# Short matmuls without use on TensorE: ahead of x, within three layer norms, ahead of each layer's first products

## The chip, the cores and the metric

One core of a Trainium2 chip runs one program. The metric is the device time of one execution in microseconds (us): 4072.93 us is the median of three runs of the kernel before (4071.39 to 4079.72). "Level" below is the granted clock of TensorE, of which the profile shows two: 1.00 (2.4 GHz) and 0.50 (1.2 GHz).

## The reference, cut to what matters

The program computes a first block (a layer norm over 528 tokens, a 31-tap convolution, an RWKV-7 recurrence, gates, and a gated feed-forward with a layer norm on either side of it), then a second block of two layers (two kinds of attention, a gated MLP, 16 experts). What bears on the change:

```python
h = layer_norm(jnp.concatenate([meta, x], axis=1), ln_in_g, ln_in_b)     # norm 0
for l in range(DEPTH):                                                   # DEPTH = 1
    p = h @ w_in[l]
    ...
    h = layer_norm(ALPHA * h + y @ w_o[l], ln1_g[l], ln1_b[l])           # norm 1
    h = layer_norm(ALPHA * h + conv_gated_mlp(h, ffn_up[l], ffn_dw[l], ffn_down[l]),
                   ln2_g[l], ln2_b[l])                                   # norm 2
...
for i in range(DEPTH_2):                                                 # DEPTH_2 = 2
    h = modulate(rmsnorm(x, g_norm1[i]), sh1, sc1)
    hc = modulate(rmsnorm(xc, g_norm1[i]), sh1c, sc1c)
    ka, va, kb, vb, qa, qb, u, v, gates = _split(h @ w_in[i], KV_SIZES + Q_SIZES)
```

All of it is in float32. The added matmuls write to PSUM and nothing reads what they write.

## The kernel before, in words

Channels lie on the 128 partitions and tokens along the free axis; the 1024 channels are KT = 8 tiles. All tensors live in one SBUF arena and one PSUM tensor of 8 banks. Each engine has its own program, written out in order, and the engines meet by semaphores; nothing reorders them, so the order on an engine is the order of the code. SyncE issues the loads of weights into two ring slots as TensorE gives them free.

The start: SyncE loads constants, the meta tokens and x (2 MB). TensorE waits for `const_in` and `x_in`, and turns x tile by tile (L2819 for 128 tokens at a time, L2820 for the 16 meta tokens). ScalarE copies each turned tile out of PSUM (L3168, L3169), and VectorE adds the tiles up as they come (L765, L768). Then six blocks of parameters are turned (L2824).

A layer norm (`ln_pe`, `ln_act`, `ln_dve`) is a chain over four engines. TensorE makes the mean by a product with a matrix of 1/1024 (L698). VectorE subtracts it from the 8 tiles (L730), ScalarE squares each (L754), and TensorE adds the squares up (L713): four matmuls for each tile that stand side by side in the array, each 32 columns of weights wide. There are two buffers for squares, so ScalarE may be two tiles ahead. ScalarE takes the root (L756), VectorE inverts it (L736), TensorE spreads it over the partitions (L718), VectorE multiplies the 8 tiles (L741), and ScalarE applies gain and offset (L3176 in norm 0, L3378 in norm 1). Each tile that comes out releases some of the first products with it (`first_products`, L522), which run tile by tile for several column groups at once. All further products of a stage are of a seven-product scheme (L563).

Norm 2 has the mean and square sums of the context between its own (L812, L829 to L845), and after it the norms of the second block's first layer (L821). At the start of a second-block layer TensorE spreads the inverse root (L1164), VectorE multiplies (L2029), ScalarE modulates (L1610), and first products follow (L522).

The changed lines are in `ln_pe`, in the TensorE program of the first block and in that of a layer. `keep_busy` takes `ident`, the 128x128 identity, as weights and as data. `ASC` is a stretch of the arena that VectorE sets to zero at the start (L3498, semaphore `ada_zero`).

Of the kernel before, what the change touches and what calls it, by code (L numbers as in the profile page):

```python
# [13 lines left out]
P = 128  # L14
D = 1024
KT = D // P
N_META = 16
SEQ = 512
T1 = N_META + SEQ
C1 = T1 // 2  # L20
KEPT = N_META - 2
# [179 lines left out]
def build(nc, I, out):  # L201
# [3 lines left out]
    def S(name):  # L205
        if name not in sems:
            sems[name] = nc.alloc_semaphore(name)
        return sems[name]

    A = ctx.enter_context(nc.sbuf_tensor("arena", [P, 53200], F32))  # L210
    PS = ctx.enter_context(nc.psum_tensor("psum", [P, 8, BANK], F32))

    def sb(off, n, p0=0, p1=P):
        return A[p0:p1, off:off + n]
# [18 lines left out]
    ident, ones_d, ones_h, mean_h = (sb(o, P) for o in (IDN, OND, BON, BOM))  # L233
# [282 lines left out]
    def first_product(pe, p, half, k, x, cn, tokens, fresh):  # L516

        w = slot[p.q][:, 0:p.kt * p.cols].rearrange("p (k n) -> p k n", k=p.kt)[:, half * p.kt // 2 + k, p.c:p.c + p.width]
        tile = x(half, 0)
        tile = tile[k] if isinstance(tile, list) else tile[:, k, :]  # L520
        loaded, moved = (w, tile) if tokens is None else (tile[:, tokens * P:tokens * P + P], w)
        return pe.matmul(PS[:, seven_banks(p)[half], 0:cn], loaded, moved, start=fresh, stop=k == p.kt // 2 - 1)  # L522

    def first_products(pe, group, x, first):

        h = group[0][0].kt // 2
        for p, cn, tokens in group:
            pe.wait_ge(S(f"w_in{p.q}"), p.landed)
        pe.wait_ge(S("acc_free"), FREE0 + group[0][0].tile - 1)
        for half in range(2):  # L530
            for k in range(h):
                pe.wait_ge(*first(half * h + k))
                for n, (p, cn, tokens) in enumerate(group):
                    if n and half and k == h - 1:
                        continue
                    mm = first_product(pe, p, half, k, x, cn, tokens, k == 0)
                    if n == 0 and k == h - 1:
                        mm.then_inc(S("sv_pe"), 1)
# [136 lines left out]
    def at(off, n, p0=0, p1=P):  # L675
        return A[p0:p1, off:off + n] if isinstance(off, int) else A[p0:p1, ds(off, n)]
# [9 lines left out]
    def stat(b, t):  # L686
        return PS[:, b:b + 2, 0:t // 2]

    def ln_pe(pe, x, t, pre, center=True, total=None, between=None):
        n = ln_n["pe"]  # L690
        ln_n["pe"] += 1
        for sem, v in pre:
            pe.wait_ge(sem, v)
        c = t // 2
        if total:
            pe.wait_ge(S("ln_total"), total[1])
            for h in range(2):
                mm = pe.matmul(PS[:, 4 + h, 0:c], ones_d, at(total[0] + h * c, c), start=True, stop=True)  # L698
            mm.then_inc(S("ln_sum"), 1)
        elif center:  # L700
            for h in range(2):
                for k in range(KT):
                    mm = pe.matmul(PS[:, 4 + h, 0:c], ones_d, at(x(k) + h * c, c), start=(k == 0), stop=(k == KT - 1))
            mm.then_inc(S("ln_sum"), 1)
        else:
            pe.nop().then_inc(S("ln_sum"), 1)
        if between:
            between()
        f = t // 4
        for k in range(KT):  # L710
            pe.wait_ge(S("ln_sq"), n * KT + k + 1)
            for q in range(4):
                mm = pe.matmul(PS[32 * q:32 * q + 32, 6, 0:f], ones_d[:, 0:32], at(LNB[0] + k % 2 * t + q * f, f),  # L713
                               start=(k == 0), stop=(k == KT - 1))
            mm.then_inc(S("ln_sq_used"), 1)
        pe.wait_ge(S("ln_rstd"), n + 1)
        for q in range(4):
            mm = pe.matmul(PS[:, 6 + q // 2, q % 2 * f:q % 2 * f + f], ident[:, 32 * q:32 * q + 1].to_broadcast([P, P]),  # L718
                           at(LNB[1], f), start=True, stop=True)
        mm.then_inc(S("ln_spread"), 1)  # L720

    def ln_dve(dve, step, x, xn, t, center=True, pre=()):
        n = ln_n["dve"]
        ln_n["dve"] += 1
        for sem, v in pre:
            dve.wait_ge(sem, v)
        if center:
            dve.wait_ge(S("ln_sum"), n + 1)
            for k in range(KT):
                nc.vector.tensor_tensor(halves(at(xn(k), t)), halves(at(x(k), t)), stat(4, t), ALU.subtract)\  # L730
                    .then_inc(S("ln_cent"), 1)
        else:
            dve.nop().then_inc(S("ln_cent"), KT)
        rstd = at(LNB[1], t // 4)
        dve.wait_ge(S("ln_sd"), n + 1)
        nc.vector.reciprocal(rstd, rstd).then_inc(S("ln_rstd"), 1)  # L736
        dve.wait_ge(S("ln_spread"), n + 1)
        dve.wait_ge(S("ln_cent"), (n + 1) * KT)
        for k in range(KT):
            src = xn(k) if center else x(k)  # L740
            nc.vector.tensor_tensor(halves(at(xn(k), t)), halves(at(src, t)), stat(6, t), ALU.mult).then_inc(S("ln_norm"), 1)  # L741
# [29 lines left out]
    def ln_tile(n):  # L771
        return lambda k: (S("ln_out"), n * KT + k + 1)
# [5 lines left out]
    total, base = {}, {}  # L778
# [97 lines left out]
    def layer(l):  # L876
# [282 lines left out]
        def _(pe):  # L1159
# [3 lines left out]
            for q in range(4):  # L1163
                mm = pe.matmul(PS[:, SPREAD, q * P:q * P + P], ident[:, 32 * q:32 * q + 1].to_broadcast([P, P]),  # L1164
                               at(RMS_X, P), start=True, stop=True)
            mm.then_inc(S("ln_xspread"), 1)
            first_products(pe, chase, h7, ln_tile(n_out))
            for n, p in enumerate(v7):
                seven_products(pe, p, of_slab(KR), h7, early_q, 2 * P, near_set, tokens=n, started=p in begun, ahead=ahead_of(p))
# [224 lines left out]
            for n in range(len(tok)):  # L1394
                h, c = n // (len(tok) // 2) * HD, n % (len(tok) // 2) * P
                mm = pe.matmul(PS[:, 6 + h // HD, c // 4:c // 4 + WIDE], at(LGT + c, P, h, h + HD), at(PICKR, WIDE, h, h + HD),
                               start=True, stop=True)
# [10 lines left out]
            for n in range(len(kinds)):  # L1408
                for m, o in enumerate((IDF, GTF)):
                    mm = pe.matmul(PS[:, 4, (2 * n + m) * N_EXP:(2 * n + m + 1) * N_EXP], at(o, P), at(SEL + n * N_EXP, N_EXP),  # L1410
                                   start=True, stop=True)
# [1098 lines left out]
    hk = lambda k: H + k * HP + 1  # L2510
# [4 lines left out]
    hk_from = lambda t: lambda k: hk(k) + t  # L2515
    LN1_T = TW + 2
# [10 lines left out]
    ADA_W, ASC, AMT = [BNS, B_], TMP + 2688, TMP + 2944  # L2527
# [137 lines left out]
    total_of = lambda n: (SUMS[n], (KT - 1) * (n + 1))  # L2665
# [143 lines left out]
    @block.tensor  # L2809
    def _(pe):  # L2810
        pe.nop().then_inc(S("acc_full"), FULL0)
        pe.wait_ge(S("const_in"), 16)
        pe.wait_ge(S("x_in"), 32)
        for k in range(KT):
# [8 lines left out]
        for t in range(n_par):  # L2823
            tr = pe.transpose(PS[:, t // 4, t % 4 * P:t % 4 * P + P], sb(PST + t * P, P), ident)  # L2824
        tr.then_inc(S("rows_turned"), 1)
        ln_pe(pe, hk, T1, [(S("x_taken"), 2 * KT)], total=total_of(0))
        first_products(pe, glu_chase, glu_x, ln_tile(0))
        for n, p in enumerate((*glu_a7, *glu_g7)):
            seven_products(pe, p, glu_sums, glu_x, glu_t, C1, lambda i: (S("glu_t"), i), started=n < N_CHASE, ahead=glu_ahead(n))
# [306 lines left out]
        for n, p in enumerate(w_o7):  # L3136
            seven_products(pe, p, proj_sums, w_o_x, w_o_t, CW, tile_sums_ready("w_o_t"),
                           first=None if n else lambda k: (S("merged"), proj_order.index(k) + 1))
        ln_pe(pe, hk_from(KEPT - 2), LN1_T, [(S("res1"), KT)], total=total_of(1))
        first_products(pe, up_chase, up_x, ln_tile(1))  # L3140
        for m, p in enumerate(ffn7):
            seven_products(pe, p, up_sums, up_x, up_t, CW, 0, started=m < N_CHASE, ahead=up_ahead(m))
# [9 lines left out]
        def ctx_mean(k):  # L3152
            rms_mean(pe, CTX_BANK, CSQ[k], CTX, k, "ln_csq", "ln_csum")

        for k in range(5):
            ctx_mean(k)
        ln_pe(pe, hk_from(N_META), SEQ, [(S("res2"), KT), (S("ctx_taken"), KT - 2)], total=total_of(2),
              between=lambda: [ctx_mean(k) for k in range(5, KT)])
        for k in range(KT):
            rms_quarters(pe, k)  # L3160
# [738 lines left out]
```

## Time and profile before

| what | value |
|---|---|
| median of 3 runs | 4072.93 us (4071.39 to 4079.72) |
| the profiled execution | 4074.46 us |
| its span, first to last instruction | 4072.7 us |
| TensorE matmul busy | 3796.6 us, 93% |
| VectorE, ScalarE, GpSimd busy | 40%, 26%, 20% |
| mean granted clock of TensorE | 0.975 |

The span and what lies around it (1.8 us) make the profiled execution's time. In the traces a float32 matmul stands as two records (L698's two matmuls of 264 columns are four records), a transposition as one; counts of records (x...) are told as the view has them. A record's duration reaches past the next one's start, so the pace of a stream is its length over its count.

### The profile page before, as it was taken

To read this page: it belongs to the slowest core of one execution; us is meant where nothing else is said; L and a number is where in the kernel's file an instruction comes from. 1 tells how busy PE (TensorE), PEld (TensorE's weight loads), DVE (VectorE), ACT (ScalarE), POOL (GpSimd) and SP (SyncE) were. 2 spreads that over 40 slices of the span, in tenths; PEclk is the share of its full clock that TensorE was granted. 3 is DMA by queue.
4 is the path that set the end of the run, shared out by engine and by line. 5 is a ranking of instruction groups with operands and counts; after the bars stand their busy time and mean duration, and the time that the engine had idled before them with its cause. 6 is when DMAs were issued, how large, how long until landed. Compare 5 with 4: busy or idle time off the path is not lost. (4 is left out here: it accounts for less than half of the span.)

```text
span 4072.7 us, 64249 instructions
## 1 busy us (share of the span) xinstructions
PE 3796.6 (93%) x27686; PEld 2536.1 (62%) x27686; DVE 1637.3 (40%) x2713; ACT 1050.2 (26%) x2220; POOL 805.7 (20%) x657
## 2 busy tenths in 40 slices
PE   8999977999999899989999799999989999979988
PEld 6777866787888666655555444444766688723322
DVE  2685864455453444356434300001444654411112
ACT  2212544312110314234211322111313441211111
POOL 2100012133540121213223111100312244300000
PEclk9999999999999899999999899999999999989999
DMA  3584300233233122010121599998220112399997
GB/s 116 192 295 166 93 19 5 90 121 98 83 91 86 54 72 70 27 42 21 62 79 69 219 394 415 412 412 339 64 91 27 42 63 104 124 375 427 427 427 305
DMA packets 196790, 673.56 MB, mean 165 GB/s; under 512 B 12174, under 2 KB 78414, under 8 KB 171678
## 3 DMA queue, kind: packets, MB, share of 16 engines
q1 hardware_dynamic: 190782, 649.53, 41.7%
q0 software_dynamic: 5728, 19.93, 1.6%
q8 instruction: 221, 3.62, 0.4%
q14 instruction: 59, 0.48, 0.0%
HBM read 647.38 MB, written 25.86 MB: 165 GB/s over the span
## 5 line engine op out<-in xcount | busy, mean ns | idle before, releaser
L563 PE MATMUL psum<-arena 128*128 128x256 f32 (+3 forms) x7120 | 1770.7, 410 | 14.3 <-DVE arena L631 6.5
L563 PEld LDWEIGHTS psum<-arena 128*128 128x128 f32 x7120 | 1348.6, 190 | 430.0 <-issue 11.2
L598 ACT ACTIVATE arena<-psum 128x256 f32<-128x256 f32 (+3 forms) x405 | 169.0, 417 | 922.6 <-PE psum L563 867.2
L1488 PE MATMUL psum<-arena 128*64 128x512 f32 x1536 | 345.2, 601 | 42.2 <-DMA arena<-in_w_e 39.2
L462 POOL TENSOR_TENSOR arena<-arena 128x512 f32<-128x512 f32 (+1 forms) x114 | 162.9, 1429 | 1006.4 <-PE psum L563 956.8
L1493 PE MATMUL psum<-arena 128*32 128x512 f32 x3072 | 347.6, 593 | 0.9 <-ACT arena L1855 0.7
L2443 DVE TENSOR_TENSOR arena<-arena,psum 128x512 f32<-128x512 f32 x32 | 22.0, 687 | 739.0 <-PE psum L1503 484.7
L1488 PEld LDWEIGHTS psum<-arena 128*64 128x64 f32 x1536 | 109.5, 138 | 264.5 <-issue 226.4
L390 PE MATMUL psum<-arena 128*128 128x265 f32 (+2 forms) x1120 | 252.7, 385 | 3.3 <-ACT arena L3198 3.3
L390 PEld LDWEIGHTS psum<-arena 128*128 128x128 f32 (+1 forms) x1120 | 208.3, 187 | 42.6 <-ACT arena L3198 3.7
L1493 PEld LDWEIGHTS psum<-arena 128*32 128x32 f32 x3072 | 98.5, 110 | 188.6 <-issue 172.0
L1503 PE MATMUL psum<-arena 128*32 128x256 f32 x3072 | 183.4, 379 | 0.0
L452 POOL TENSOR_TENSOR arena<-arena 128x512 f32<-128x512 f32 (+1 forms) x114 | 142.4, 1249 | 206.7 <-DMA arena<-in_w_rwkv_out 73.5
L618 DVE TENSOR_TENSOR arena<-arena,psum 128x256 f32<-128x256 f32 (+3 forms) x98 | 45.0, 459 | 332.0 <-PE psum L563 332.0
L1503 PEld LDWEIGHTS psum<-arena 128*32 128x32 f32 x3072 | 100.2, 110 | 106.5 <-issue 57.3
L3548 DVE SCALAR_TENSOR_TENSOR arena<-arena 128x514 f32<-128x514 f32 x240 | 161.3, 745 | 0.0
L631 DVE TENSOR_TENSOR arena<-arena,psum 128x256 f32<-128x256 f32 (+1 forms) x91 | 43.4, 482 | 266.5 <-PE psum L563 262.9
L454 POOL TENSOR_TENSOR arena<-arena 128x512 f32<-128x512 f32 (+1 forms) x114 | 142.0, 1246 | 8.9
L2466 DVE SCALAR_TENSOR_TENSOR arena<-psum,arena 128x512 f32<-128x512 f32 (+1 forms) x96 | 67.3, 706 | 182.9 <-PE psum L1452 167.1
L455 POOL TENSOR_TENSOR arena<-arena 128x512 f32<-128x512 f32 (+1 forms) x114 | 140.3, 1231 | 0.0
L2936 PE MATMUL psum<-arena 64*64 64x64 f32 x4544 | 99.1, 228 | 41.7 <-issue 26.4
L611 DVE TENSOR_TENSOR arena<-arena,psum 128x256 f32<-128x256 f32 (+3 forms) x98 | 44.9, 458 | 187.4 <-PE psum L563 167.0
(419 smaller groups left out, 4078.1 us busy)
## 6 DMA issues: line engine op xcount, KB each, us to landing
arena<-in_w_e SPq DMA_DIRECT2D x192, 2048.0 KB, 15.1
arena<-in_w_in SPq DMA_DIRECT2D x38, 2048.0 KB, 8.1
arena<-in_w_ada SPq DMA_DIRECT2D x24, 2048.0 KB, 11.6
arena<-in_ffn_up SPq DMA_DIRECT2D x22, 1024.0 KB, 7.6
arena<-in_w_branch SPq DMA_DIRECT2D x6, 2048.0 KB, 7.7
arena<-in_ffn_down SPq DMA_DIRECT2D x8, 1408.0 KB, 8.1
arena<-in_w_in SPq DMA_DIRECT2D x16, 512.0 KB, 4.4
arena<-in_w_out SPq DMA_DIRECT2D x4, 2048.0 KB, 7.9
```

The costliest lines, as they stand in the source:

```text
L390: mm = pe.matmul(PS[0:m, 2 * region + c, 0:cn], w[0:kp, k, j * P:j * P + m], rhs(k, c0, cn), start=(k == 0), stop=(k == s.kt - 1))
L452: tt(s1, block(1, 0), block(1, 1), ALU.add).then_inc(S("sv_sum"), 1)
L454: tt(s2, s1, block(0, 0), ALU.subtract).then_inc(S("sv_sum"), 1)
L455: tt(block(1, 0), block(0, 0), block(1, 0), ALU.subtract).then_inc(S("sv_sum"), 1)
L462: tt(a12, a12, sums(p)[1], ALU.subtract).then_inc(S("sv_sum"), 1)
L563: mm = pe.matmul(PS[:, bank, 0:cn], loaded, moved, start=fresh and k == 0, stop=k == h - 1, skip_group_check=not fresh)
L598: nc.scalar.activation(dst, PS[:, c if made == M5 else a, 0:cn], ACT.Copy, scale=scale).then_inc(S("sv_cp"), 1)
L1488: mm = pe.matmul(PS[c * HD:c * HD + HD, b + (m > 0), :], x(kk), w[:, k, c * BW:c * BW + BW], start=(kk == 0), stop=(kk == KT - 1))
L1493: pe.matmul(PS[r:r + 32, b + (m > 0), :], x(kk)[:, a:a + 32], w[:, k, c * BW:c * BW + BW], start=(kk == 0), stop=(kk == KT - 1))
L1503: mm = pe.matmul(PS[c * 32:c * 32 + 32, b + 2, (m > 0) * CTX:(m > 0) * CTX + CTX], xc(kk), cut, start=(kk == 0), stop=(kk == KT - 1))
L2936: mm = pe.matmul(PS[q:q + HD, bank + i // QH, c:c + CH], lhs(i, p0), rhs(i, p0), start=(j == 0), stop=(j == len(terms) - 1))
L3548: nc.vector.scalar_tensor_tensor(out=at(ck(k), TW), in0=at(j + ak(k) + KEPT, TW), scalar=pc("conv_w", n), in1=at(ck(k), TW), op0=ALU.mult, ...
```

## The change: 101 added matmuls

31 matmuls of 128x256 on zeros stand ahead of the wait for x. `ln_pe` gets four counts: before the norm's first wait, after each tile of squares, after the last of them, and after the spread. They are (4, 1, 5, 5) for norm 0, (5, 1, 4, 5) for norm 1 and (0, 0, 12, 4) for norm 2, which makes 22, 22 and 16 matmuls of 128x128. In each of the two layers 5 more stand between the spread and the first products. No wait but that for `ada_zero` is added, nothing is removed, and the other engines' programs are as before.

```diff
+    def keep_busy(pe, bank, count):
+
+        for _ in range(count):
+            pe.matmul(PS[:, bank, 0:P], ident, ident, start=True, stop=True)
+
-    def ln_pe(pe, x, t, pre, center=True, total=None, between=None):
+    def ln_pe(pe, x, t, pre, center=True, total=None, between=None, busy=(0, 0, 0, 0)):
         n = ln_n["pe"]
         ln_n["pe"] += 1
+        keep_busy(pe, 7, busy[0])
         for sem, v in pre:
             pe.wait_ge(sem, v)
...
             mm.then_inc(S("ln_sq_used"), 1)
+            keep_busy(pe, 7, busy[1])
+        keep_busy(pe, 7, busy[2])
         pe.wait_ge(S("ln_rstd"), n + 1)
...
         mm.then_inc(S("ln_spread"), 1)
+        keep_busy(pe, 4, busy[3])
...
             mm.then_inc(S("ln_xspread"), 1)
+            keep_busy(pe, 4, 5)
             first_products(pe, chase, h7, ln_tile(n_out))
...
         pe.nop().then_inc(S("acc_full"), FULL0)
+        pe.wait_ge(S("ada_zero"), 1)
+        for _ in range(31):
+            pe.matmul(PS[:, 7, 0:2 * P], sb(ASC, P), sb(ASC, 2 * P), start=True, stop=True)
         pe.wait_ge(S("const_in"), 16)
         pe.wait_ge(S("x_in"), 32)
...
-        ln_pe(pe, hk, T1, [(S("x_taken"), 2 * KT)], total=total_of(0))
+        ln_pe(pe, hk, T1, [(S("x_taken"), 2 * KT)], total=total_of(0), busy=(4, 1, 5, 5))
...
-        ln_pe(pe, hk_from(KEPT - 2), LN1_T, [(S("res1"), KT)], total=total_of(1))
+        ln_pe(pe, hk_from(KEPT - 2), LN1_T, [(S("res1"), KT)], total=total_of(1), busy=(5, 1, 4, 5))
...
-        ln_pe(pe, hk_from(N_META), SEQ, [(S("res2"), KT), (S("ctx_taken"), KT - 2)], total=total_of(2),
+        ln_pe(pe, hk_from(N_META), SEQ, [(S("res2"), KT), (S("ctx_taken"), KT - 2)], total=total_of(2), busy=(0, 0, 12, 4),
               between=lambda: [ctx_mean(k) for k in range(5, KT)])
```

TensorE's order in norm 1 before: mean, 32 matmuls of squares, spread, first products.

```order
L698 MATMUL psum<-arena 128x258 x2
L713 MATMUL psum<-arena 32x129 x32
L718 MATMUL psum<-arena 128x129 x4
L522 MATMUL psum<-arena 128x257 x15
L563 MATMUL psum<-arena 128x257 x16
```

Those five rows follow one another with waits alone between them. The same place now (L692 is the added matmul, L704 the mean, L719 the squares, L726 the spread).

```order
L692 MATMUL psum<-arena 128x128 x5
L704 MATMUL psum<-arena 128x258 x2
L719 MATMUL psum<-arena 32x129 x4
L692 MATMUL psum<-arena 128x128
...
L719 MATMUL psum<-arena 32x129 x4
L692 MATMUL psum<-arena 128x128 x5
L726 MATMUL psum<-arena 128x129 x4
L692 MATMUL psum<-arena 128x128 x5
L522 MATMUL psum<-arena 128x257 x15
```

One added matmul now stands between any two tiles of squares, five behind the last tile (one and four), and five on either side of the norm. At the program's start the order on TensorE is now this (L2824 the added matmuls, L2832 and L2833 the turns of x).

```order
L2819 UNCONDITIONAL_BRANCH
L2824 MATMUL psum<-arena 128x256 x31
L2832 MATMUL psum<-arena 128x128 x4
L2833 MATMUL psum<-arena 128x16
L2832 MATMUL psum<-arena 128x128 x4
```

Before, the first turns stood right behind the branch; 31 matmuls are now ahead of them.

## Rows read from the trace of the kernel before

**Rows 1.** The page: the span, and TensorE's busy time, share and records.

```profile
span 4072.7 us, 64249 instructions
PE 3796.6 (93%) x27686; PEld 2536.1 (62%) x27686; DVE 1637.3 (40%) x2713; ACT 1050.2 (26%) x2220; POOL 805.7 (20%) x657
```

**Rows 2.** Windows in norm 0: stretch, length, each engine's busy us, PEclk, DMA share, GB/s.

```profile
24.00:26.00 2.00, 0.32 (x8) 0.16 (x8) 2.00 (x4) 0.89 (x2) 1.92 (x3) 0.98 1.05 398
26.00:28.00 2.00, 1.83 (x28) 0.49 (x24) 2.00 (x4) 1.67 (x3) 1.02 (x1) 0.50 0.80 294
42.00:44.00 2.00, 2.00 (x8) 1.65 (x7) 1.74 (x3) 0.75 (x2) 0.00 (x0) 0.76 0.00 0
```

**Rows 3.** Two lines' transpositions: count, ns min/median/max, first and last start.

```profile
L2819 PE MATMUL psum<-arena x32: 421/421/474, 11.3 to 20.8; 128*128 128x128 f32 x32
L1285 PE MATMUL psum<-arena x208: 272/273/474, 1781.1 to 3270.9; 128*128 128x128 f32 x104
```

**Rows 4.** Timeline of the start: start us, us, engine, line, xcount [idle before <-releaser].

```profile
1.67 0.27 DVE L3498 MEMSET arena<- 128x256 f32 x1
11.28 1.09 PE L2819 MATMUL psum<-arena 128*128 128x128 f32 x4 [11.28 <-DMA arena<-in_x]
...
20.07 1.11 PE L2819 MATMUL psum<-arena 128*128 128x128 f32 x4
20.18 0.60 ACT L3168 ACTIVATE arena<-psum 128x512 f32<-128x512 f32 x1 [0.59 <-PE psum L2820]
20.67 0.18 ACT L3169 ACTIVATE arena<-psum 128x16 f32<-128x16 f32 x1
...
23.00 1.13 PE L698 MATMUL psum<-arena 128*128 128x264 f32 x4 [0.24 <-DVE arena L768]
```

**Rows 5.** Timeline, TensorE from norm 0 on.

```profile
25.80 1.28 PE L713 MATMUL psum<-arena 128*32 128x132 f32 x16 [1.68 <-ACT arena L754]
...
33.60 2.12 PE L718 MATMUL psum<-arena 128*128 128x132 f32 x8 [2.03 <-DVE arena L736]
...
37.48 9.63 PE L522 MATMUL psum<-arena 128*128 128x264 f32 x30 [1.75 <-ACT arena L3176]
...
54.51 20.86 PE L563 MATMUL psum<-arena 128*128 128x264 f32 x93
```

**Rows 6.** Timeline, TensorE in norm 1.

```profile
936.91 1.72 PE L698 MATMUL psum<-arena 128*128 128x258 f32 x4 [2.02 <-DVE arena L768]
...
944.57 1.26 PE L713 MATMUL psum<-arena 128*32 128x129 f32 x16 [0.21 <-ACT arena L754]
...
947.32 2.09 PE L718 MATMUL psum<-arena 128*128 128x129 f32 x8 [1.49 <-DVE arena L736]
...
951.13 8.32 PE L522 MATMUL psum<-arena 128*128 128x257 f32 x30 [1.73 <-ACT arena L3378]
```

**Rows 7.** Norm 2: a window, then the spread's line of the timeline.

```profile
1364.00:1366.00 2.00, 1.18 (x16) 0.40 (x16) 1.97 (x3) 1.16 (x4) 0.00 (x0) 0.50 1.05 406
...
1369.06 2.07 PE L718 MATMUL psum<-arena 128*128 128x128 f32 x8 [3.73 <-DVE arena L3854]
```

**Rows 8.** The layers' first products: timeline of both, and a window of the first.

```profile
1389.74 12.16 PE L522 MATMUL psum<-arena 128*128 128x256 f32 x44 [1.72 <-ACT arena L1610]
...
2877.61 12.33 PE L522 MATMUL psum<-arena 128*128 128x256 f32 x44 [1.72 <-ACT arena L1610]
...
1389.70:1394.60 4.90, 4.86 (x12) 3.92 (x13) 4.90 (x7) 4.83 (x7) 0.00 (x0) 0.50 0.58 114
```

**Rows 9.** Timeline: small matmuls at the upper level, and narrow ones between wide ones.

```profile
2862.67 0.43 PE L821 MATMUL psum<-arena 128*32 128x128 f32 x8
2863.03 0.30 PEld L1452 LDWEIGHTS psum<-arena 128*128 128x128 f32 x2 [0.20 <-issue]
...
2864.08 0.42 PE L821 MATMUL psum<-arena 128*32 128x128 f32 x8
...
3217.72 1.50 PE L1296 MATMUL psum<-arena 128*128 128x128 f32 x12
```

## The prediction, made before the change was run

> **What bounds the kernel now.** I read the page first, then windows and timelines of the stretches where TensorE waits. The page says that TensorE is busy 93% of 4072.7 us [rows 1]: what counts is how fast it runs and where it stands still. The mean granted clock of 0.975 says that some 2.5% of the span, or 5% of it at half speed, is all that a better clock could touch; the five places of the change hold a part of that. The windows of norm 0 show it: PEclk is 0.98 while TensorE is busy 0.32 us of 2, then 0.50, and stays there into the window from 42 us, whose mean of 0.76 puts the rise near 43 us, 5.5 us after the first products had begun to run without a break [rows 2, 5].
>
> The column must not be trusted before its first change: it has no record there. The durations tell the level of the start. A transposition of 128 columns has a median of 421 ns in the turns of x, and 273 ns where the same shape runs at 3217 us [rows 3]. So x is turned at the lower level.
>
> **The start: x.** The zeros that the added matmuls read are ready at 1.94 us, x lands at 11.28 [rows 4]. A long stream at the upper level has 93 records of 264 columns in 20.86 us, 0.224 us each [rows 5], so 256 columns are 0.2175 us. An added matmul is two records, as the mean's two matmuls are four [rows 4]: 31 are 62 records or 13.5 us at the upper level, and 27.0 us at the lower. They begin at the lower. How soon does dense work raise it? 5.5 us in norm 0 (above); in the first layer the window up to 4.9 us into the products is still at 0.50 [rows 8]. I take 4.5 us, in which half the work is done, so 2.25 us are added: the block ends at 1.94 + 13.5 + 2.25 = 17.7 us. That is 6.4 us after x has landed, and the turns, which are next on TensorE, start that much later. Everything in norm 0 hangs on them, and nothing hides it.
>
> In return the turns go faster. Before, a tile comes every (20.07 - 11.28) / 7 = 1.26 us, 10.1 us for eight, and ScalarE waits for it; at the upper level ScalarE's two copies (0.60 + 0.18 us) are the next limit, 0.78 us a tile, 6.2 us [rows 4]. That gives back 3.9. The term is +2.5 us. Its ends are +6.4 (the turns no faster) and -3.9 (the block out of the way when x lands).
>
> By the Trainium skill, "TensorE: Matmul & The Clock Gate", section "Part 4: PE-mode transpose", transpose-mode work does not engage the upper level as matmuls do. The trace agrees in part: 32 transpositions ran from 11.3 to 20.8 us without it [rows 3], yet the mean's four records at 23.00 take 1.13 us, the pace of the upper level, with nothing but transpositions ahead of them [rows 4]. By the rule the term would be +6.4, and it is a rival below.
>
> **Norm 0.** What the level is worth there: the spread's 8 records take 2.12 us [rows 5], half at the upper level, -1.0. The first products take 9.63 us for 30 records; at 0.224 each they are 6.7, -2.9. I count TensorE as their limit, as it is now. The squares gain nothing. Ahead of the change a tile costs (1.26 + 0.21) / 2 = 0.735 us there, taken from norm 1 [rows 6]. Now a full matmul stands between narrow ones. Where the trace has such a change at the upper level, the wide weights load 0.36 us after the narrow group began, and after the wide ones (two records of 512 columns, 0.87 us by the price above) the narrow ones begin 0.18 us later [rows 9]. With the added matmul at two records of 1.50 / 12 = 0.125 us [rows 9], a tile costs 0.36 + 0.25 + 0.18 = 0.79 us, +0.5 us for eight. At the lower level it is 0.63 + 0.50 + 0.18 = 1.3, +4.5 us for eight: the price if the level is lost. ScalarE's squares queue behind this, as a buffer comes free only when TensorE has read it. The five behind the squares need 1.25 us of an idle 2.03, and the five behind the spread 1.25 of 1.75, so at the upper level both are hidden; at the lower the second five overrun by 0.75 [rows 5].
>
> Is it held? Before, it fell during the 1.68 us idle between mean and squares, when TensorE had done only the mean's four records since the turns [rows 2, 5]. That idle stays. Now four matmuls more fill the time ahead of the mean, and a matmul stands beside each tile after it. I take it as held: -3.4 us. If it falls: squares +3, products still -2.5 because ten more matmuls run ahead of them, +0.5.
>
> **Norm 1.** Held, the mean is -0.6 (1.72 to 1.1), the squares +0.5, the spread -1.0, and the products 8.32 to 30 x 0.218 = 6.5, -1.8: -2.9 us [rows 6]. But the idle ahead of the mean is 2.02 us, of which the five added fill 1.25, and there is the wait for the first squares behind it, so that this norm is the likelier one to lose the level; then the squares cost +3.5, and mean, spread and products give back 1.5: +2.0. I take -0.5, between the two.
>
> **Norm 2.** Its squares are as before and the level is 0.50 at their end [rows 7]. The twelve fill an idle of 3.73 us; at the upper level they need 3.0, at the lower 6.0, and overrun by 2.3. The spread is 1.0 us shorter at the upper level. What follows it, VectorE's and ScalarE's passes, follows its end. They start at the lower and raise it on the way: -0.4, with ends at -1.0 and +2.3.
>
> **The layers.** 44 records at 0.2175 are 9.6 us, against 12.16 and 12.33 now [rows 8], so at most -2.6 and -2.7. Five matmuls at the lower level are 2.5 us in an idle of 1.72: at worst +0.8 each. The gap being filled, TensorE works without a break from the spread's start, some 3.8 us earlier than before (a spread like norm 2's 2.07 [rows 7], and the idle of 1.72), and if the level rises that much earlier, half of it is gained: -1.9, less a bit for the overrun. -1.8 each, -3.6 in all.
>
> **The sum**: +2.5 - 3.4 - 0.5 - 0.4 - 3.6 = -5.4 us against the profiled execution's 4074.46. That is 4069.1. That execution is 1.5 us above the median of the three runs, so the median should be 4067.5; I say 4068. The second layer's last stage waits for weights of the experts, but their loads are released by TensorE's progress, so an earlier start passes through.
>
> **Rivals.**
> - *The level holds everywhere*: -3.4 - 2.9 - 1.0 - 5.3 with +2.5 or less at the start, -10.1, so 4063. If an added matmul of zeros were one record instead of two, the block would end near 11 us and the start give -3.9: -16.5, 4056. For it: the counts fill most of each idle. Against: the idles between mean and squares stay, and every float32 matmul in the rows is two records.
> - *The turns let the level fall* (the rule above): the start costs +6.4, and the rest is as forecast: -1.5 in all, 4071. For it: the lower level through 11.3 to 20.8 us. The same time comes out if the level is lost in norm 0 as well as norm 1.
> - *Slower: the block of zeros runs at the lower level to its end*. Then it ends at 1.94 + 27.0 = 28.9 us, x is 17.7 us late and turned no faster, and with -7.9 from the other places the kernel is 9.8 us slower than the median, 4083. The point from which it decides: once the block ends later than 11.28 + 3.9 + 7.9 = 23.1 us, the start costs more than all the rest gives. For it: nothing in the trace shows what a matmul on zeros does to the level. Against: all other dense matmuls raised it.
>
> **How the numbers follow.** Chances: the forecast 0.45 (its own range 4062 to 4075), held everywhere 0.25, turns or norms without it 0.16, slower 0.14. The measurement can tell some 0.2% from no change, 4064.8 to 4081.1. Faster than that: 0.13 of the forecast, 0.22 of the first rival and 0.01 of the second, 0.36. Slower: 0.12 of the last. The rest, 0.52, is within. The range 4057 to 4081 leaves out the one-record case (0.05) and most of the slower one (0.11).
>
> **What would show it.** In the profile after: the last of the 31 ends near 17.7 us, and x's tiles then come each 0.78 us (a tile each 1.26 would be the second rival; an end near 29 the third, near 11 the first). The mean of norm 0 starts near 25.5 us instead of 23.0. Squares come each 0.8 us, and 1.3 where the level is lost; PEclk in the windows of the two norms says which. First products of 6.7 us in norm 0 and near 10.3 in the layers. I would be wrong in kind if the level fell in spite of the added matmuls in all five places, or if the kernel's later stages swallowed the shift.

## The result: 0.23% slower, and the profile after

The changed kernel takes 4084.74 us (median of 10 runs, 4077.12 to 4092.76) against 4073.72 us (10 runs, 4069.69 to 4080.09) of the kernel before, run beside it: the ratio is 1.0023, with a 95% interval of 1.0014 to 1.0032. The prediction said 4068 us, within 4057 to 4081. The measured time lies above that range, and the kernel became slower where it was forecast to become faster.

The page of the profile after, which answers to [rows 1]: TensorE has 202 records more, two for each of the 101 added matmuls, and the span of this execution is 9.8 us longer.

```profile
span 4082.5 us, 64653 instructions
PE 3822.3 (94%) x27888; PEld 2564.0 (63%) x27888; DVE 1642.2 (40%) x2713; ACT 1051.5 (26%) x2220; POOL 809.9 (20%) x657
```

The start comes first. Two windows of TensorE while it works on zeros (stretch, length, each engine's busy us with records, PEclk, DMA share, GB/s) show at which level the block ran, and then the turns of x by their line (count, duration in ns min/median/max, first and last start).

```profile
2.00:8.00 6.00, 6.00 (x14) 4.83 (x15) 0.00 (x0) 0.09 (x1) 0.00 (x0) 1.00 0.94 349
8.00:18.00 10.00, 10.00 (x47) 8.77 (x47) 0.00 (x0) 0.00 (x0) 0.00 (x0) 1.00 0.71 184
...
L2832 PE MATMUL psum<-arena x32: 272/273/329, 18.5 to 24.3; 128*128 128x128 f32 x32
```

The column PEclk has no record before its first change, so the counts are to be read: 14 records in 6.0 us are 0.43 us each, the lower level; 47 in 10.0 us are 0.21, the upper. The level rose some 6 us into the block, and the turns then ran at it: 273 ns at the median, where before they took 421 [rows 3].

Then norm 0. TensorE's timeline after (start us, us, engine, line, out<-in, records [idle before <-releaser]); L2824 is the block, L704 the mean, L719 the squares, L692 the added matmuls, L726 the spread, L522 the first products, L563 all that follows. It answers to [rows 4, 5].

```profile
2.00 16.64 PE L2824 MATMUL psum<-arena 128*128 128x256 f32 x62 [2.00 <-DVE arena L3511]
18.47 0.60 PE L2832 MATMUL psum<-arena 128*128 128x128 f32 x4
...
29.17 2.10 PE L704 MATMUL psum<-arena 128*128 128x264 f32 x4 [2.75 <-DVE arena L777]
32.75 0.67 PE L719 MATMUL psum<-arena 128*32 128x132 f32 x8 [1.47 <-ACT arena L763]
...
34.07 0.67 PE L719 MATMUL psum<-arena 128*32 128x132 f32 x8
...
45.35 1.21 PE L726 MATMUL psum<-arena 128*128 128x132 f32 x8
...
48.31 6.92 PE L522 MATMUL psum<-arena 128*128 128x264 f32 x30 [0.64 <-ACT arena L3189]
55.06 7.28 PE L563 MATMUL psum<-arena 128*128 128x264 f32 x32
```

The mean starts at 29.17 us; the forecast was 25.5, and before it was 23.00 [rows 4]. Ahead of it TensorE stood 2.75 us still and waited for VectorE's sums (L777). Its four records then took 2.10 us, not 1.13: the level had gone. The windows show where.

```profile
26.00:28.00 2.00, 0.42 (x4) 0.23 (x3) 1.90 (x2) 0.43 (x2) 1.65 (x1) 1.00 0.70 259
28.00:30.00 2.00, 0.83 (x2) 0.76 (x3) 1.01 (x3) 0.00 (x0) 0.00 (x0) 0.64 0.03 10
30.00:32.00 2.00, 1.27 (x3) 0.42 (x2) 0.69 (x2) 0.00 (x0) 0.00 (x0) 0.50 0.00 0
```

So the squares came 34.07 - 32.75 = 1.32 us apart and not 0.8.

Why was VectorE late? The same line's durations after and, below it, before: six sums of 128x528 elements each. Then GpSimd's sums of weights (L452, L454, L455) in the timeline after, and the first of them and VectorE's last sum in that of before.

```profile
L777 DVE TENSOR_TENSOR arena<-arena x6: 708/1146/1592, 21.6 to 28.3; 128x528 f32<-128x528 f32 x6
```

```profile
L768 DVE TENSOR_TENSOR arena<-arena x6: 707/708/709, 15.8 to 22.1; 128x528 f32<-128x528 f32 x6
```

```profile
22.95 1.31 POOL L452 TENSOR_TENSOR arena<-arena 128x512 f32<-128x512 f32 x1 [22.50 <-DMA arena<-in_w_in]
24.34 1.62 POOL L454 TENSOR_TENSOR arena<-arena 128x512 f32<-128x512 f32 x1
25.93 1.72 POOL L455 TENSOR_TENSOR arena<-arena 128x512 f32<-128x512 f32 x1
```

```profile
22.14 0.71 DVE L768 TENSOR_TENSOR arena<-arena 128x528 f32<-128x528 f32 x1 [0.55 <-ACT arena L3169]
...
23.17 1.26 POOL L452 TENSOR_TENSOR arena<-arena 128x512 f32<-128x512 f32 x1 [22.72 <-DMA arena<-in_w_in]
```

Before, VectorE's last sum ended at 22.85 us and GpSimd's first began at 23.17, released by its weights' landing. The change moved x and left the weights where they were: now most of the six sums, from 21.61 to 29.03 us, fall beside GpSimd's and take up to 1592 ns, and GpSimd's take 1.62 and 1.72 us.

Norm 1 and the layers, which answer to [rows 6, 8]:

```profile
949.43 1.11 PE L704 MATMUL psum<-arena 128*128 128x258 f32 x4 [0.92 <-DVE arena L777]
952.05 0.43 PE L719 MATMUL psum<-arena 128*32 128x129 f32 x8 [1.52 <-ACT arena L763]
...
952.83 0.43 PE L719 MATMUL psum<-arena 128*32 128x129 f32 x8
...
953.61 0.66 PE L719 MATMUL psum<-arena 128*32 128x129 f32 x8
...
954.92 0.66 PE L719 MATMUL psum<-arena 128*32 128x129 f32 x8
...
966.21 6.74 PE L522 MATMUL psum<-arena 128*128 128x257 f32 x30 [0.61 <-ACT arena L3391]
972.79 2.55 PE L563 MATMUL psum<-arena 128*128 128x257 f32 x11
...
1403.83 9.81 PE L522 MATMUL psum<-arena 128*128 128x256 f32 x44
...
2887.15 10.61 PE L522 MATMUL psum<-arena 128*128 128x256 f32 x44
```

In norm 1 the level went with the third tile of squares: two tiles come 0.78 us apart, the others 1.31. In the layers the first products take 9.81 and 10.61 us instead of 12.16 and 12.33.

From rows of this kind each place has a length that a shift of what lies ahead does not touch: from the mean's start to the first L563 in the norms, from the spread's start to it in the layers, and in norm 2 from the context's first mean matmul to the first matmul of the layer's norms. In us, with the gain or loss against before:

| place | before | forecast | after |
|---|---|---|---|
| start: the mean of norm 0 begins | 23.00 | +2.5 | 29.17, +6.2 |
| norm 0 | 23.94 | -3.4 | 25.89, +1.95 |
| norm 1 | 22.38 | -0.5 | 23.36, +1.0 |
| norm 2 | 17.35 | -0.4 | 17.76, +0.4 |
| layer 1 | 15.76 | -1.8 | 13.62, -2.1 |
| layer 2 | 15.93 | -1.8 | 13.30, -2.6 |
| sum | | -5.4 | +4.7 |

The measured loss is 1.0023 of 4073.72, 9.4 us (5.7 to 13.0). The places give about half of it in the one execution that was profiled; the rest is taken up behind the experiments.

### The profile page after: what moved, and what is told of

It is laid out like the page before. It is cut to its first block and busy times, and to the rows that moved or that the text cites. A ratio compares the mean times of both kernels' runs of the same rounds, so it can differ in the third digit from the quotient of the medians.

```text
span 4082.5 us, 64653 instructions
## 1 busy us (share of the span) xinstructions
PE 3822.3 (94%) x27888; PEld 2564.0 (63%) x27888; DVE 1642.2 (40%) x2713; ACT 1051.5 (26%) x2220; POOL 809.9 (20%) x657
## 5 line engine op out<-in xcount | busy, mean ns | idle before, releaser
L563 PE MATMUL psum<-arena 128*128 128x256 f32 (+3 forms) x7120 | 1771.5, 411 | 14.3 <-DVE arena L631 6.5
L563 PEld LDWEIGHTS psum<-arena 128*128 128x128 f32 x7120 | 1349.2, 190 | 430.2 <-issue 11.3
L390 PE MATMUL psum<-arena 128*128 128x265 f32 (+2 forms) x1120 | 254.3, 387 | 3.3 <-ACT arena L3211 3.3
L390 PEld LDWEIGHTS psum<-arena 128*128 128x128 f32 (+1 forms) x1120 | 209.4, 188 | 43.1 <-ACT arena L3211 3.7
L452 POOL TENSOR_TENSOR arena<-arena 128x512 f32<-128x512 f32 (+1 forms) x114 | 144.9, 1271 | 203.1 <-DMA arena<-in_w_rwkv_out 72.2
L618 DVE TENSOR_TENSOR arena<-arena,psum 128x256 f32<-128x256 f32 (+3 forms) x98 | 45.1, 460 | 326.8 <-PE psum L563 326.8
L454 POOL TENSOR_TENSOR arena<-arena 128x512 f32<-128x512 f32 (+1 forms) x114 | 142.4, 1249 | 8.9
L455 POOL TENSOR_TENSOR arena<-arena 128x512 f32<-128x512 f32 (+1 forms) x114 | 140.9, 1236 | 0.0
L2949 PEld LDWEIGHTS psum<-arena 64*64 64x64 f32 x4544 | 84.6, 141 | 59.5 <-issue 33.9
## 6 DMA issues: line engine op xcount, KB each, us to landing
arena<-in_w_e SPq DMA_DIRECT2D x192, 2048.0 KB, 14.3
```

What stands on the lines that cost most here:

```text
L390: mm = pe.matmul(PS[0:m, 2 * region + c, 0:cn], w[0:kp, k, j * P:j * P + m], rhs(k, c0, cn), start=(k == 0), stop=(k == s.kt - 1))
L452: tt(s1, block(1, 0), block(1, 1), ALU.add).then_inc(S("sv_sum"), 1)
L454: tt(s2, s1, block(0, 0), ALU.subtract).then_inc(S("sv_sum"), 1)
L455: tt(block(1, 0), block(0, 0), block(1, 0), ALU.subtract).then_inc(S("sv_sum"), 1)
L563: mm = pe.matmul(PS[:, bank, 0:cn], loaded, moved, start=fresh and k == 0, stop=k == h - 1, skip_group_check=not fresh)
L2949: mm = pe.matmul(PS[q:q + HD, bank + i // QH, c:c + CH], lhs(i, p0), rhs(i, p0), start=(j == 0), stop=(j == len(terms) - 1))
```

## The experiments

Each is one kernel with its edit against the changed kernel. "Sum of places" below means the sum that the table above makes, for that kernel's profile.

**The block alone.** The 31 matmuls of zeros, no others (all three norms as norm 0 in the diff).

```diff
-        ln_pe(pe, hk, T1, [(S("x_taken"), 2 * KT)], total=total_of(0), busy=(4, 1, 5, 5))
+        ln_pe(pe, hk, T1, [(S("x_taken"), 2 * KT)], total=total_of(0), busy=(0,) * 4)
...
-            keep_busy(pe, 4, 5)
```

> Of the change only the 31 matmuls ahead of x are kept. Theory S (the loss is made at the start): the block ends near 18.4 us, x's turns come each 0.78 us, VectorE's last sums of x meet GpSimd's weight sums and take 1.2 us instead of 0.7, so the mean of norm 0 starts near 29.2 us instead of 23.0 and the kernel is some 6 us slower than before, +0.15%. Rival B (only the block's length counts, the collision costs nothing): the mean starts near 26 us, +3 us. Rival D (the rest of the loss comes from a drift in the convolution and the recurrence, where the level changes at other places once the start is shifted): +10 us, of which 4 arise between 60 and 930 us.

Measured: 1.0015 (1.0003 to 1.0027). Sum of places +5.0 us; the start alone makes +5.6, as the mean comes at 28.59 us after an idle of 3.82 us for VectorE. VectorE's sums take up to 1770 ns: the collision is there without any other added matmul. The block by itself is a loss.

**All but the block.**

```diff
-        pe.wait_ge(S("ada_zero"), 1)
-        for _ in range(31):
-            pe.matmul(PS[:, 7, 0:2 * P], sb(ASC, P), sb(ASC, 2 * P), start=True, stop=True)
```

> The change without the 31 matmuls ahead of x. Theory S: squares of norms 0 and 1 with a matmul between them at 1.3 us a tile instead of 0.74 (+4.5 in each where the level is lost), spread and first products give back 4 and 3, norm 2 +0.4, the layers -4.8: -2 to -4 us in all against the kernel before. Rival N (the norms' added matmuls are the loss): 0 to +5 us. Rival D: +2 or more, with the excess between 60 and 930 us.

Measured: 0.9976 (0.9965 to 0.9987). In its profile x is turned at the lower level, the mean is at 24.29 us (the added matmuls ahead of it run at the lower level and delay it by 1.3), and from there on TensorE runs at the upper level through all of norm 0, the squares 0.78 us apart: norm 0 is 20.08 us long, -3.9. Norm 1 lost the level (+1.0). The rest of the change is worth a gain, and the block turns it into a loss.

**A block that ends before x lands**, 14 matmuls and nothing else (the edits above, and this one).

```diff
-        for _ in range(31):
+        for _ in range(14):
```

> Of the change only the block ahead of x is kept, with 14 matmuls instead of 31. Theory S: the block ends between 9.5 and 11 us, before x lands at 11.3; turns each 0.78 us; the sums end before GpSimd's first weight sums at 23 us, so no collision; the mean of norm 0 starts near 19 instead of 23.0: -4 us, -0.1%. If transpositions do not hold the level: turns of 1.26 us, the mean at 23, 0 us. Rival D: the start's gain is lost again between 60 and 930 us, 0 us in all.

Measured: 0.9988 (0.9977 to 0.9998). Its timeline on TensorE (L2831 the turns, L704 the mean, L522 the first products):

```profile
11.41 0.63 PE L2831 MATMUL psum<-arena 128*128 128x128 f32 x4 [0.39 <-DMA arena<-in_x]
...
19.50 1.13 PE L704 MATMUL psum<-arena 128*128 128x264 f32 x4 [0.87 <-DVE arena L777]
...
33.31 9.35 PE L522 MATMUL psum<-arena 128*128 128x264 f32 x30 [1.75 <-ACT arena L3188]
```

The block is out of the way at 11.0 us, the turns run at the upper level and the mean begins 3.5 us earlier than before. The first products still take 9.35 us, as the level was lost in the squares.

**The layers' matmuls alone** (no block, and all three norms as norm 0 in the diff).

```diff
-        for _ in range(31):
-            pe.matmul(PS[:, 7, 0:2 * P], sb(ASC, P), sb(ASC, 2 * P), start=True, stop=True)
...
-        ln_pe(pe, hk, T1, [(S("x_taken"), 2 * KT)], total=total_of(0), busy=(4, 1, 5, 5))
+        ln_pe(pe, hk, T1, [(S("x_taken"), 2 * KT)], total=total_of(0), busy=(0,) * 4)
```

> Of the change only the five matmuls in each of the two layers are kept. Theory S: the first products take 9.8 to 10.6 us instead of 12.2 and 12.3, -2.2 and -2.6 us at the ends of the two stages, -4.8 us in all, -0.12%. Rival P (the level rises when it would have anyway, and the profile of the changed kernel was a lucky one): products of 12 us, 0 us in all.

Measured: 0.9992 (0.9981 to 1.0004), a ratio that does not tell it from no change. The profiles do: here the first products take 9.73 and 9.74 us, and the two places are -2.4 and -3.5. In all ten profiles of this document that have the five matmuls these products take 9.7 to 10.7 us, in the four that lack them 11.4 to 12.6.

**No block, and no matmul beside the squares** (norm 1 likewise: (5, 0, 4, 5)).

```diff
-        for _ in range(31):
-            pe.matmul(PS[:, 7, 0:2 * P], sb(ASC, P), sb(ASC, 2 * P), start=True, stop=True)
...
-        ln_pe(pe, hk, T1, [(S("x_taken"), 2 * KT)], total=total_of(0), busy=(4, 1, 5, 5))
+        ln_pe(pe, hk, T1, [(S("x_taken"), 2 * KT)], total=total_of(0), busy=(4, 0, 5, 5))
```

> The change without the 31 matmuls ahead of x and without those between the tiles of squares. If the matmuls between squares are what costs in the norms: norm 1 ends 1.5 to 3 us earlier against its start than in the kernel before (the run with them: 1.0 later), norm 0 ends 2 to 3 earlier, and the kernel is 0.25 to 0.35% faster than before. Rival (they hold the level, so that norm 0 gains by them): norm 0 loses the level without them, its spread and first products give nothing back, and the kernel is slower than the run with them.

Measured: 0.9970 (0.9957 to 0.9982). Norm 0 is -3.35, norm 1 -2.0, though the level was lost in both: in the squares of norm 0, and by the first squares of norm 1.

**One matmul beside each tile of squares in norms 0 and 1, and nothing else** (no block, none in norm 2 and the layers, norm 1 as norm 0 in the diff).

```diff
-        ln_pe(pe, hk, T1, [(S("x_taken"), 2 * KT)], total=total_of(0), busy=(4, 1, 5, 5))
+        ln_pe(pe, hk, T1, [(S("x_taken"), 2 * KT)], total=total_of(0), busy=(0, 1, 0, 0))
```

> Of the change only the one matmul after each tile of squares in norms 0 and 1 is kept. If their price is that of the lower level: squares come each 1.3 us instead of 0.74, the root of norm 0 is released 3 to 4.5 us later against its mean, that of norm 1 too, 6 to 9 us in all, +0.15 to +0.22%. Rival (they raise or hold the level and pay for themselves): 0 us or less, with squares each 0.8 us.

Measured: 1.0017 (1.0007 to 1.0026). In norm 0 the mean took 2.03 us, mostly at the lower level; the level was up for two tiles and fell at the third, and from there a tile took 1.33 us:

```profile
27.10 0.43 PE L719 MATMUL psum<-arena 128*32 128x132 f32 x8
...
29.08 0.67 PE L719 MATMUL psum<-arena 128*32 128x132 f32 x8
...
30.41 0.67 PE L719 MATMUL psum<-arena 128*32 128x132 f32 x8
```

Norm 0 is +2.75 and norm 1, where all the squares ran at the lower level, +3.85. By itself this count is a loss. With the other counts beside it and the level held it was none: norm 0 was -3.9 in the kernel with all but the block.

**The whole change, with GpSimd held back** until the mean is done.

```diff
+        pool.wait_ge(S("ln_sum"), 1)
         for p in (*glu_a7, *glu_g7):
             seven_first_sums(pool, nc.gpsimd.tensor_tensor, p, glu_sums)
```

> The whole change, and GpSimd's first weight sums wait for the mean of norm 0. If VectorE's sums of x are slow because GpSimd works beside them: they take 0.7 us again, the mean starts near 26 us instead of 29.2, TensorE's idle ahead of it shrinks from 2.75 us to under 1, the level need not fall there, and norm 0 ends 3 to 6 us earlier than in the changed kernel: 4 to 8 us slower than before turns into 2 to 5. GpSimd's sums end near 31 us, before the first products need them. Rival (the sums are slow for another reason, for one because of TensorE's added matmuls): 1.2 us a sum and the mean at 29.2 as in the changed kernel.

Measured: 1.0003 (0.9993 to 1.0013), below the interval of the whole change. By their line, VectorE's sums, then TensorE's timeline:

```profile
L777 DVE TENSOR_TENSOR arena<-arena x6: 708/708/709, 20.1 to 24.1; 128x528 f32<-128x528 f32 x6
...
25.00 1.13 PE L704 MATMUL psum<-arena 128*128 128x264 f32 x4
27.60 0.43 PE L719 MATMUL psum<-arena 128*32 128x132 f32 x8 [1.47 <-ACT arena L763]
...
29.37 0.67 PE L719 MATMUL psum<-arena 128*32 128x132 f32 x8
30.69 0.67 PE L719 MATMUL psum<-arena 128*32 128x132 f32 x8
...
48.80 7.28 PE L563 MATMUL psum<-arena 128*128 128x264 f32 x32
```

All six sums take 708 ns again, and the mean begins at 25.00 us, 4.2 us earlier than in the changed kernel. That shows the cause of the late mean: GpSimd's sums beside VectorE's, and not the added matmuls on TensorE, which are all still there. The level was lost all the same, at the third tile of squares; norm 0 is 23.80 us, -0.1.

**14 of zeros, no matmul beside the squares, none in norm 2** (norm 1: (5, 0, 4, 5), norm 2: zeros).

```diff
-        for _ in range(31):
+        for _ in range(14):
...
-        ln_pe(pe, hk, T1, [(S("x_taken"), 2 * KT)], total=total_of(0), busy=(4, 1, 5, 5))
+        ln_pe(pe, hk, T1, [(S("x_taken"), 2 * KT)], total=total_of(0), busy=(4, 0, 5, 5))
```

> 14 matmuls ahead of x, none between squares, none in norm 2, all others as in the change. If the places add up: the start -3.7, norm 0 -2 to -3, norm 1 -1.5 to -3, the layers -4.8: -12 to -14.5 us, -0.3 to -0.35%. Rival (a gain at the start is lost later, as the level changes at other places): -5 to -8 us as without the block.

Measured: 4065.85 us, 0.9965 (0.9952 to 0.9979): faster than both kernels. The mean is at 19.92 us, norm 0 -3.45, norm 1 -2.5, layers -1.6 and -2.5.

**The same, with five matmuls behind the mean** of norms 0 and 1, in the wait for the first squares.

```diff
+        keep_busy(pe, 7, 5 if n < 2 else 0)
         f = t // 4
         for k in range(KT):
             pe.wait_ge(S("ln_sq"), n * KT + k + 1)
```

> As the kernel with 14 matmuls of zeros and none beside the squares, and five matmuls more right behind the mean, in norms 0 and 1, which at the upper level fill 1.25 of the 1.47 us that TensorE waits there for the first tile of squares. First theory, the level is lost in that wait: then it is kept, the squares stay 0.61 us apart, the ten matmuls behind them take 1.28 us instead of 2.50 and the spread 1.07 instead of 1.87, so that norm 0 ends some 0.8 us earlier than in that kernel, norm 1 alike, and the ratio is about 0.9960. Rival, the narrow matmuls of the squares lose it by themselves: the window of the squares still shows 0.50, the spread still takes 1.87 us, and the ratio stays at 0.9965.

Measured: 4066.37 us, 0.9967 (0.9954 to 0.9979). The level was 1.00 through both norms, and both are shorter than in the kernel without the five: norm 0 -4.6, norm 1 -4.0. The gain that the first theory asked for is in the profile, 1.2 and 1.6 us instead of its 0.8; the ratio, with 0.12% on either side, cannot tell it.

**14 of zeros and all the rest of the change.**

```diff
-        for _ in range(31):
+        for _ in range(14):
```

> The change with 14 matmuls of zeros instead of 31, all else in it. First theory, the start costs by its length and the late turns run VectorE's sums into GpSimd's, while a matmul beside each tile of squares costs 4 to 5 us in norm 0 once the level is lost: VectorE's sums take 0.78 us each, the mean starts near 20 us, the squares come 1.33 us apart after the second or third, and the ratio is near 0.9985, some 0.2 points above the kernel without the matmuls beside the squares. Rival, those matmuls hold the level once it has been up from the first turn on: squares 0.78 us apart throughout, first products as early as in the kernel without them or earlier, and the ratio is 0.9965 or below.

Measured: 4072.41 us, 0.9981 (0.9972 to 0.9991). The ratio is what the first theory gave; its profile is what the rival gave: squares 0.78 us apart in both norms, norm 0 -3.9 and norm 1 -2.9. The profiled execution, 4064.37 us, is the fastest of the ten (up to 4077.18), so the same code may hold the level in some executions only. The next run asks that.

**The same kernel once more, and the one with five behind the mean once more**, one execution each.

> The kernel with 14 matmuls of zeros and the rest of the change, profiled in a second execution. In the first the level was held through norms 0 and 1, with 1.47 and 1.52 us of idle between mean and squares and the squares 0.78 us apart. First theory, whether an idle of that length loses the level differs from one execution to the next: this profile shows it lost in at least one of the two norms, with squares 1.3 us apart from there on, and that norm 3 to 5 us longer. Rival, the code decides: 0.78 us apart in both norms again.

> The kernel with five matmuls behind the mean, profiled in a second execution. In the first both norms kept the level, with idles of 0.36 and 0.41 us in that place. First theory, a filled idle keeps it in every execution: squares 0.61 us apart, PEclk 1.00 in the windows of both norms, spreads of 1.17 us. Rival, chance here too: the level is lost in at least one norm, and its spread takes 1.9 us.

Measured: 4064.18 us for the kernel with 14 of zeros, 4057.84 for the one with five behind the mean.

TensorE in norm 1 in the first and in the second execution of the kernel with 14 of zeros:

```profile
939.53 0.43 PE L719 MATMUL psum<-arena 128*32 128x129 f32 x8 [1.52 <-ACT arena L763]
...
940.30 0.43 PE L719 MATMUL psum<-arena 128*32 128x129 f32 x8
...
956.34 7.12 PE L563 MATMUL psum<-arena 128*128 128x257 f32 x32
```

```profile
934.12 0.66 PE L719 MATMUL psum<-arena 128*32 128x129 f32 x8 [1.52 <-ACT arena L763]
...
935.44 0.66 PE L719 MATMUL psum<-arena 128*32 128x129 f32 x8
...
956.23 7.12 PE L563 MATMUL psum<-arena 128*128 128x257 f32 x32
```

The code, the idle of 1.52 us and the mean ahead of it (1.11 us) are the same. In one the squares are 0.77 us apart and norm 1 takes 19.44 us (-2.9), in the other 1.32 and 24.74 (+2.4): 5.3 us between two executions of one program. Norm 0 kept the level in both. The whole time does not show those 5.3 us (4064.37 and 4064.18), as the stretch ahead of norm 1 was 5.6 us shorter in the second execution (below).

With the five behind the mean, the second execution kept it through norm 1 (18.34 us, as in the first) and lost it in norm 0, but only at the last tile, with little left to lose. A timeline of norm 0 there:

```profile
25.75 0.43 PE L720 MATMUL psum<-arena 128*32 128x132 f32 x8 [0.21 <-ACT arena L764]
26.36 0.67 PE L720 MATMUL psum<-arena 128*32 128x132 f32 x8 [0.18 <-ACT arena L764]
26.95 2.50 PE L692 MATMUL psum<-arena 128*128 128x128 f32 x10
29.25 1.28 PE L727 MATMUL psum<-arena 128*128 128x132 f32 x8
```

Norm 0 took 19.66 us, 0.36 more than in the first execution. The first theory missed here, as the level was not kept in every execution; so did the rival's spread of 1.9 us. That execution took 4057.84 us, the shortest of all that were run.

**The sums and the ratios.** Where both are to be had, in us (the ratio's interval in brackets):

| kernel | sum of places, one profile | measured, all runs |
|---|---|---|
| block alone | +5.0 | +6.1 (1.2 to 11.0) |
| all but the block | -6.4 | -9.8 (-14.3 to -5.3) |
| 14 of zeros alone | -4.9 | -4.9 (-9.4 to -0.8) |
| layers alone | -4.6 | -3.3 (-7.7 to 1.6) |
| no block, none beside the squares | -12.9 | -12.2 (-17.5 to -7.3) |
| beside the squares alone | +5.9 | +6.9 (2.9 to 10.6) |
| whole, GpSimd held back | -2.6 | +1.2 (-2.9 to 5.3) |
| 14, none beside the squares | -13.2 | -14.3 (-19.6 to -8.6) |
| the same, five behind the mean | -17.2 | -13.5 (-18.8 to -8.6) |
| 14, all the rest | -15.0 | -7.8 (-11.4 to -3.7) |
| the whole change | +4.7 | +9.4 (5.7 to 13.0) |

Nine sums lie within their interval. The kernel with 14 and all the rest does not: its profile is of the execution that kept both norms, the fastest of its ten; the second execution's sum, -9.8, lies within. Nor does the changed kernel, 1.0 us short of its interval. In the changed kernel's execution the level also fell in an idle of 3.31 us ahead of the convolution (L390), which before had kept it, and the 64 records behind the idle took 16.18 us instead of 14.57. All fourteen profiles have that idle at 3.31 us: four kept the level over it, ten lost it, for 16.0 to 17.5 us. What stands between the convolution (L390's first matmul) and the mean of norm 1 took 793.47 us before and 797.87 after; but it also took 800.98 and 795.36 us in the two executions of one kernel, and 805.05 and 794.02 in those of the other, and the 793.47 of the kernel before is the shortest of all fourteen. So these 4 us can't be put down to the change by a profile of each. Whether they are a cost of it stays open.

## Why the prediction was wrong

**The start, +2.5: the step that failed.** Its first two parts came near: the turns began behind the block at 18.47 us for the 17.7 forecast, the level rose in the block, and the turns came 0.78 us apart as forecast. (I took 4.5 us for the rise where my rows gave 5.5 and over 4.9; it took some 6.) What failed is the sentence that then makes ScalarE's two copies "the next limit" and the mean's start 25.5 us. Behind the copies stand VectorE's sums, and I took them at their 0.71 us without asking what else would run at 22 to 28 us. GpSimd's sums of weights start when their weights land, at about 23 us, whatever x does. Turning x 7.2 us later put the one upon the other. The term was +6.2; with GpSimd held back it is +2.0.

By the Trainium skill, "SBUF — State Buffer", section "Who interferes with whom", a VectorE instruction with two SBUF inputs contends with a GpSimd instruction that reads SBUF, and one with at most one SBUF input (outside the two-port modes) does not. The traces agree with both halves. The sums read the arena twice and went from 708 to a median of 1146 ns beside GpSimd. The subtractions of the mean read the arena and PSUM, and eight took 4.99 us before, from 24.38 us on, with GpSimd at work until 27.01, and 5.01 us after, with GpSimd done. The rule would have pointed at the miss, though not at its size: it speaks of the very pair of instructions that the shift brought together.

**Norm 0, -3.4: the second step that failed.** The sizes were right at either end: -3.8 to -3.9 in the three profiles with the change's own counts that kept the level, -0.1 where it went at the third tile (forecast +0.5). The choice "I take it as held" was the error. In the changed kernel the 2.75 us of idle that the collision made took the level before the mean had begun, so the mean lost 1.0 and the first two tiles of squares 0.9 more than where the level went at the third: +1.95. With the collision gone it was lost too, as told. The idle of 1.47 us between mean and squares stands in all of these executions; some kept the level over it, some lost it within two tiles behind it. I had a price for both cases and gave one of them all the weight. By size this is the larger miss: of the 10.1 us between the forecast's sum and the table's, norm 0 makes 5.4 and the start 3.7. Against the kernel with GpSimd held back, the collision makes 4.2 of the start and 2.1 of norm 0.

One price was misread as well. The 0.735 us a tile from norm 1 was read at the lower level (granted clock 0.50 from 940 to 946 us). At the upper level tiles with nothing between them come 0.60 to 0.65 us apart (the kernel with five behind the mean), so that "the squares gain nothing" does not hold, and a matmul beside a tile costs some 0.15 us there and not 0.055.

**Norm 1, -0.5, and norm 2, -0.4**: +1.0 and +0.4, within the ends given. The twelve of norm 2 took 5.0 us, between the 3.0 and 6.0 of the two levels. Norm 1 kept at -2.9 and lost at +2.4 are both shown, for -2.9 and +2.0 forecast.

**The layers, -1.8 each**: -2.1 and -2.6. The forecast of half the stretch gained was a little low.

**The rivals.** The turns did not let the level fall: in the changed kernel the 32 of them, with nothing but transpositions beside them, ran at 273 ns for 6 us. By the Trainium skill, "TensorE: Matmul & The Clock Gate", section "Part 4: PE-mode transpose", transpose-mode work does not engage the upper level. The runs speak against it as a rule: besides those 6 us, in the kernel without block and without matmuls beside the squares the level rose in the midst of the turns of x, with only transpositions ahead, as two rows of its timeline show.

```profile
15.12 1.11 PE L2829 MATMUL psum<-arena 128*128 128x128 f32 x4
...
16.33 0.66 PE L2829 MATMUL psum<-arena 128*128 128x128 f32 x4
```

The slower case as I wrote it, a block at the lower level to its end at 28.9 us, did not come either: the level rose. That its 4083 us lies near the measured time is chance. Its general point did. It put the break-even at a start that costs more than all the rest gives, and that came about with another cause: a start of +6.2, and a rest of -1.4 instead of -7.9. About half of the measured loss, 4.7 of 9.4 us, lies outside these places, and its cause stays open.

## What to carry to other kernels

A shift is not only a delay: list what runs at fixed times, such as work released by a DMA's landing, and see which instructions of the shifted engine it will now meet. Filler that is meant to hold a clock must be out of the way when the work it waits for arrives (14 matmuls gained 4.9 us where 31 lost 6.1), and must stand in an idle that it fits: alone beside the squares it cost 2.75 and 3.85 us, most of it once the level was gone, behind the mean it shortened the norms by 1.2 and 1.6 in the profiles. Where a state is lost in one execution and kept in another, forecast a mixture of the two prices, and take a second profile of the same kernel before a cause is read from one.

## What the runs showed of the hardware that I had not expected

- Matmuls on zeros raise the granted clock like others: 0.43 us a record, then 0.21 from about 8 us on.
- Transpositions alone raised it in one execution at about 16.2 us (above). In the kernel before, the 32 of [rows 3] passed without it, and only the mean behind them, at 23.00 us, ran at the upper level [rows 4]; with the layers' matmuls alone the mean at that place took 2.10 us, still the lower level.
- Whether an idle keeps the level is not settled by its length: 3.31 us ahead of the convolution kept it in four profiles and lost it in ten; 1.52 us in norm 1 kept it and lost it in two executions of one program.
- VectorE's sums beside GpSimd's: 708 ns alone, up to 1592 together, and GpSimd's from 1.27 to 1.72 us, so both engines lose.
- The stretch from the convolution to the mean of norm 1 differs by 11.0 us between two executions of one program (805.05 and 794.02 us).
